# A hybrid streaming encoder step on eight cores: sixteen constant products, squares among the key blocks, and a last norm scaled by ScalarE

## The chip, the cores and the metric

The kernel runs on the 8 cores of one Trainium2 chip. Each core has its own TensorE (matrix products), VectorE, ScalarE, GpSimd (POOL) and SyncE (SP, which here issues transfers and nothing else), which run their own instruction streams and meet at semaphores. Every core runs the same program on other data, with no traffic between cores. The metric is the device time of the slowest core, in microseconds (us). Smaller is better.

## The reference, cut to what matters

One inference step of a two-layer trunk for two request groups: a prompt of 512 frames and a running stream of 64 frames, each frame 1024 wide. The second layer attends over the keys and values computed once after the first.

```python
def trunk(x, ...):
    # layer 0
    a, c, n, m = mlstm_layer(x, g_mix_norm[0], w_mlstm_in[0], ...)   # q, k, v, o and gates = rmsnorm(x) @ w_in
    x = x + a
    f, conv_rows = conv_ffn(x, ...); x = x + f                       # 1024 -> 2 x 2816 -> 1024
    kv = rmsnorm(x, g_kv_norm) @ w_kv
    # layer 1
    q = rmsnorm(x, g_mix_norm[1]) @ w_sb_q[0]
    x = x + stick_breaking_attention(q, k_all, v_all) @ w_sb_o[0]
    f, conv_rows = conv_ffn(x, ...); x = x + f
    y = rmsnorm(x, g_final)
    return y, c, n, m, conv_rows, k_new, v_new

def rmsnorm(x, g):
    return x * rsqrt(mean(x * x, axis=-1) + 1e-6) * g
```

Everything is float32. The kernel splits the operands of the large products into a high and a low part (float32r) and sums three products for each.

## The kernel before, in words

**Tiling.** Each core computes 128 final tokens (W) and, for the first layer's memory, the keys, values and gates of the 512 tokens (NT) that end with them. x stands transposed in SBUF, as KT = 8 pieces of 128 channels by 512 tokens. Weights arrive as blocks of 128 by 1024 floats (512 KB) in the 13 slots of `wraw`; SP issues them in the order in which TensorE uses them, each when the block 13 places before is used up. `RUNS` lists the passes; the first two (`FAST_RUNS`), one of kind A (layer 0, keys) and one of kind B (layer 1), are what these inputs need. The others run only if a flag, which the attention of pass B computes, says so. `both_paths` (lines 533 to 542) is the frame of every engine: the two passes, a wait for the flag, a load of it into a register of the engine's sequencer (line 539), and a branch (line 540) around the long path.

**The start (pass A, `run_a`).** SP issues the norm weights `gain` (4 KB, line 574), then the first piece of x (576), the first half of the first key block (577), the second piece of x, the other half, and then pairs of x in turn with key blocks 1 to 3. Meanwhile TensorE runs WARM = 12 products of a constant 128 by 128 tile with itself (line 1026). For each piece m, ScalarE writes `gain * x` in float32r into `xhl` (line 1140) and VectorE the rest that this lost (line 1466). A weight block is split in the same way: ScalarE rounds it into `whi` (line 1053, halves 1064), VectorE subtracts into `wlo` (line 1340, halves 1352). After pieces 1, 3 and 5 (`SPLIT_AT`) both engines split one block, after piece 7 the fourth. ScalarE waits for `gain_loaded` before all of this, and so does VectorE. TensorE multiplies block by block, 24 products of 512 columns for each (lines 786 to 788), once the block and the pieces are split.

The root of the mean square of x comes from another chain: behind the fourth split ScalarE squares the eight raw pieces (line 1151) into a ring `sq0` of 3 tiles; VectorE adds them up in `rstd_t` (line 1461, seven additions), each of which frees a tile of the ring; ahead of the fourth key block TensorE multiplies the sum with a constant matrix (line 802), which waits for the last addition.

**The end (pass B, `run_b`).** The last matrix products finish the two banks of y, 512 columns each, one after the other. ScalarE takes the squares of each with their sum (line 1307), then the logarithm and the exponential for the root (1310, 1311). VectorE multiplies the first bank with the final norm weights into `xy` (1733), refines the root (1736 to 1741), and signals `y_root`. Then ScalarE scales the first half, out of `xy` (1313), while VectorE scales the second straight from its bank with the weights (1745). SP waits for each half and stores it (line 603). Only behind this do ScalarE and VectorE come to the flag of lines 538 to 540. Line 327 stands for the frame around the engines' programs: at the end each engine drains, and all meet before the program ends.

Of the kernel before, what the change touches and what calls it, by code (L numbers as in the profile page):

```python
# [77 lines left out]
WARM = 12  # L78
# [246 lines left out]
def build(nc, A, O):  # L325
    ctx = ExitStack()
    with ctx:
# [135 lines left out]
        y_ready = [sem(f"y_ready{c}") for c in range(2)]  # L463
# [69 lines left out]
        def both_paths(eng, run):  # L533

            for r in range(FAST_RUNS):
                run(r)

            eng.wait_ge(flag_ready, 1)
            short = eng.value_load(flag[0:1, 0:1])
            with eng.If(short == 1):  # L540
                for r in range(FAST_RUNS, len(RUNS)):
                    run(r)


        @block.sync
        def _(dma):
# [10 lines left out]
            def run(r):  # L557
                kind, ws = RUNS[r]
                if kind == "A":
                    n = A_NO[r]  # L560
                    if r == FAST_RUNS:
                        for c in range(2):
                            dma.wait_ge(y_ready[c], 1)
# [9 lines left out]
                    if r == 0:  # L573
                        dma.dma_start(gain[:, :], A["par"][:, C_MIXA:C_MIXA + KT]).then_inc(gain_loaded, 16)
# [18 lines left out]
                else:  # L593
                    load_blocks(r, 0, NB)
                    if r >= FAST_RUNS:
                        for c in range(2):
                            dma.wait_ge(y_ready[c], B_NO[r] + 1)
# [3 lines left out]
            for c in range(2):  # L601
                dma.wait_ge(y_ready[c], 1)
# [434 lines left out]
        def _(act):  # L1037
# [93 lines left out]
            def run_a(r, ws):  # L1131
                b0, n = FIRST[r], A_NO[r]
                s0 = SPLIT[b0]
                stat = [None] + [NORMS.squares[r, k] for k in (1, 2)]
                for m in range(KT):
# [7 lines left out]
                    if m in SPLIT_AT:  # L1143
                        split_until(s0 + SPLIT_AT.index(m) + 1)
                split_until(s0 + 4)
                for m in range(KT):
                    if m >= NSQ0:
                        act.wait_ge(sq0_used, (KT - 1) * n + max(m - NSQ0, 1))
                    elif n and m == 0:
                        act.wait_ge(sq0_used, (KT - 1) * n)  # L1150
                    a(sq0[:, m % NSQ0, :], xraw[:, m, :], ACT.Square).then_inc(sq0_ready, 1)
# [90 lines left out]
            def run_b(r, general):  # L1242
# [59 lines left out]

                act.preload_act_table_set(LN_EXP)
# [7 lines left out]
                a(yst[:, 3:4], yst[:, 3:4], ACT.Exp, scale=-0.5).then_inc(y_raw, 1)  # L1311
                act.wait_ge(y_root, n + 1)
                a(y2[:, 0:512], xy[:, 0:512], ACT.Copy, scale=yst[:, 4:5]).then_inc(y_ready[0], 1)
# [4 lines left out]

            act.wait_ge(warm_ready, 1)
            a(nr[:, 0:1], neg_one[:, 0:1], ACT.Copy)  # L1320
            act.wait_ge(gain_loaded, 16)
            both_paths(act, run)
# [3 lines left out]
        def _(dve):  # L1326
# [125 lines left out]
            def run_a(r, ws):  # L1452
# [11 lines left out]
                for m in range(KT):  # L1464
# [5 lines left out]
                    if m in SPLIT_AT:  # L1470
                        split_until(s0 + SPLIT_AT.index(m) + 1)
                split_until(s0 + 4)
# [552 lines left out]
```

## Time and profile before

| | us |
|---|---|
| median of 3 runs | 433.46 (433.44 to 434.23) |
| the profiled execution | 430.75 |
| its spans, slowest to fastest core | 428.9 (core 7) to 426.0 |
| TensorE busy | 412.2 (96%) |
| VectorE busy | 271.6 (63%) |
| ScalarE busy | 233.2 (54%) |
| HBM, mean over the span | 259 GB/s |

A span goes from a core's first instruction to its last; what lies around it is in the time and not in the span. The profile shows the slowest core in full, and can be asked for the others. An instruction's idle time is that of its engine ahead of it, with what released it. Matmuls overlap, so their record lasts longer than their distance to the next one. TensorE's granted clock is given as a share of 2.4 GHz, so that 0.5 is 1.2 GHz.

### The profile page before, as it was taken

Reading aid. Unit: us, or ns where it says so; the run is one execution under the profiler, and the core shown is the slowest. Engines: PE = TensorE matmul, PEld = TensorE weight load, DVE = VectorE, ACT = ScalarE, POOL = GpSimd, SP = SyncE. Lnnn points to the kernel's source line nnn. Section 1 sums busy time; section 2 is a strip of 40 time slices with the busy share of each in tenths; the row PEclk is TensorE's granted clock in tenths of the full one; section 3 lists DMA queues with packets and bytes.
Section 4 is the critical chain, followed back from the end, with each engine's and each line's share of the span. In section 5 each row is a group of like instructions: output and inputs, shape, how many; then the busy total and the mean of one; then the engine's idle time right before and its main releaser. Section 6 shows DMA issues by size and latency. Waiting matters only on the chain.

```text
span 428.9 us, 5956 instructions; the slowest of 8 cores (426.0 to 428.9 us)
## 1 busy us (share of the span) xinstructions
PE 412.2 (96%) x2153; PEld 327.7 (76%) x2153; DVE 271.6 (63%) x517; ACT 233.2 (54%) x384; POOL 13.1 (3%) x32
## 2 busy tenths in 40 slices
PE   5999999999999989999999999999999999999993
PEld 5776878899989867777777599866997777777761
DVE  5755656014367699999997320135648999989962
ACT  3764445030535877667776361044668577776643
POOL 3200010000000000000000100000000000000000
PEclk9799999999999999999999999999999999999998
DMA  7999447043658998999999999987579899999921
GB/s 189 311 324 301 172 127 249 5 148 102 197 189 259 278 332 270 347 327 345 339 325 338 326 300 303 348 301 242 176 248 316 291 306 323 354 336 330 272 94 55
DMA packets 32484, 111.49 MB, mean 260 GB/s; under 512 B 3864, under 2 KB 5160, under 8 KB 32448
## 3 DMA queue, kind: packets, MB, share of 16 engines
q1 hardware_dynamic: 30848, 106.25, 76.1%
q0 software_dynamic: 1600, 4.79, 3.6%
q8 instruction: 19, 0.31, 0.3%
q14 instruction: 17, 0.14, 0.1%
HBM read 109.14 MB, written 1.89 MB: 259 GB/s over the span
## 4 chain that ended last, share of the span: by engine, by line
PE 85%; DMA 5%; DVE 4%; ACT 3%; issue 1%; SPq 0%; ACTq 0%; DVEq 0%
PE banks L663 17%; PE banks L726 8%; PE banks L705 7%; PE banks L707 7%; PE banks L706 7%; PE banks L786 6%; PE banks L787 5%; PE banks L788 5%; DMA wraw<-in_down 3%; PE banks L688 3%; PE banks L728 2%; PE banks L730 2%; PE banks L715 2%; PE banks L729 2%; ACT whi L1053 2%; PE banks L901 2%
## 5 line engine op out<-in xcount | busy, mean ns | idle before, releaser
L1340 DVE TENSOR_TENSOR wlo<-wraw,whi 128x1024 fp32r<-128x1024 f32 x121 | 144.7, 1221 | 19.4 <-ACT whi L1053 16.1
L1053 ACT ACTIVATE whi<-wraw 128x1024 fp32r<-128x1024 f32 x121 | 126.4, 1052 | 41.6 <-PE banks L707 38.6
L705 PE MATMUL banks<-whi,xf 128*128 128x512 f32 x176 | 77.1, 438 | 0.4 <-DVE wlo L1340 0.4
L707 PE MATMUL banks<-whi,xf 128*128 128x512 f32 x176 | 69.7, 396 | 0.0
L706 PE MATMUL banks<-wlo,xf 128*128 128x512 f32 x176 | 69.7, 396 | 0.0
L786 PE MATMUL banks<-whi,xhl 128*128 128x512 f32 x96 | 39.8, 414 | 3.4 <-DVE wlo L1352 3.4
L705 PEld LDWEIGHTS banks<-whi,xf 128*128 128x128 f32 x176 | 33.2, 188 | 11.9 <-issue 5.1
L726 PE MATMUL banks<-wraw,hid 128*128 128x512 f32 x88 | 41.9, 593 | 0.0
L706 PEld LDWEIGHTS banks<-wlo,xf 128*128 128x128 f32 x176 | 33.2, 189 | 10.7 <-issue 3.8
L707 PEld LDWEIGHTS banks<-whi,xf 128*128 128x128 f32 x176 | 33.1, 188 | 8.1
L787 PE MATMUL banks<-wlo,xhl 128*128 128x512 f32 x96 | 38.8, 405 | 0.0
L788 PE MATMUL banks<-whi,xhl 128*128 128x512 f32 x96 | 38.8, 404 | 0.0
L663 PE MATMUL banks<-xn,wraw 128*128 128x128 f32 x256 | 29.2, 275 | 0.0
L663 PEld LDWEIGHTS banks<-xn,wraw 128*128 128x128 f32 x256 | 29.1, 192 | 0.1
L786 PEld LDWEIGHTS banks<-whi,xhl 128*128 128x128 f32 x96 | 18.6, 194 | 8.4 <-issue 3.8
L726 PEld LDWEIGHTS banks<-wraw,hid 128*128 128x128 f32 x88 | 15.3, 190 | 9.7 <-issue 9.1
L787 PEld LDWEIGHTS banks<-wlo,xhl 128*128 128x128 f32 x96 | 18.7, 195 | 4.7 <-issue 0.2
L788 PEld LDWEIGHTS banks<-whi,xhl 128*128 128x128 f32 x96 | 18.6, 194 | 4.7
L1104 ACT ACTIVATE gel<-acc,par 128x128 f32<-128x128 f32 x44 | 15.0, 389 | 12.5 <-DVE acc L1420 12.5
L728 PE MATMUL banks<-whi,hb 128*128 128x512 f32 x44 | 19.9, 451 | 1.2 <-DVE wlo L1340 0.7
L1114 ACT ACTIVATE tok<-banks,rstd 128x512 f32<-128x512 f32 x22 | 15.1, 685 | 5.6 <-PE banks L707 5.5
L730 PE MATMUL banks<-whi,hb 128*128 128x512 f32 x44 | 17.6, 399 | 0.0
(228 smaller groups left out, 539.1 us busy)
## 6 DMA issues: line engine op xcount, KB each, us to landing
wraw<-in_up SPq DMA_DIRECT2D x88, 512.0 KB, 8.1
wraw<-in_down SPq DMA_DIRECT2D x44, 512.0 KB, 10.3
wraw<-in_wv SPq DMA_DIRECT2D x8, 512.0 KB, 22.3
wraw<-in_wo SPq DMA_DIRECT2D x8, 512.0 KB, 4.8
wraw<-in_wout SPq DMA_DIRECT2D x8, 512.0 KB, 4.4
wraw<-in_wka SPq DMA_DIRECT2D x8, 512.0 KB, 11.7
wraw<-in_wqb SPq DMA_DIRECT2D x8, 512.0 KB, 11.5
wraw<-in_wva SPq DMA_DIRECT2D x8, 512.0 KB, 10.1
```

Source lines behind the costliest of these rows:

```text
L663: ins = mm(out, wraw[:, b % NRAW, k * P:(k + 1) * P], src[:, k0 + k, :], start=(first and k == 0), stop=(last and k == n - 1))
L705: mm(out, xf[:, i, 0, :], hi, start=(i == 0), stop=False)
L706: mm(out, xf[:, i, 0, :], lo, start=False, stop=False)
L707: ins = mm(out, xf[:, i, 1, :], hi, start=False, stop=(i == KT - 1))
L726: return mm(y[c], hid[:, g % 3, 1, :], wraw[:, b % NRAW, cols], start=False, stop=(f == FT - 1))
L728: mm(y[c], hb[:, g % 3, 0, :], hi, start=first, stop=False)
L730: return mm(y[c], hb[:, g % 3, 1, :], hi, start=False, stop=False)
L786: mm(outs[t], xhl[:, k, 0, toks], hi, start=(k == 0), stop=False)
L787: mm(outs[t], xhl[:, k, 0, toks], lo, start=False, stop=False)
L788: ins = mm(outs[t], xhl[:, k, 1, toks], hi, start=False, stop=(k == KT - 1))
L1053: a(whi[:, s % NSP, :], wraw[:, c % NRAW, :], ACT.Copy).then_inc(w_high, 1)
L1340: v.tensor_tensor(wlo[:, s % NSP, :], wraw[:, c % NRAW, :], fb(whi[:, s % NSP, :]), ALU.subtract).then_inc(w_split, 1)
```

## The change

Six edits:

- WARM is 16: TensorE runs four more constant products ahead of its work.
- The transfer of `gain` is issued by ScalarE, as its first instruction, and no longer by SP ahead of the first piece of x.
- ScalarE squares pieces 0, 1 and 2 after the splits that follow pieces 1, 3 and 5, and pieces 3 to 7 behind the fourth split as before. VectorE adds the first two squares after its low part of piece 7, ahead of the fourth split, and the other six behind it.
- ScalarE's and VectorE's part of the last norm is a function `finish`, which `both_paths` calls behind the load of the flag; the branch stays behind it.
- VectorE multiplies the second bank of y with the weights into `xy` too, ahead of its wait for `y_raw`; it no longer scales anything.
- ScalarE scales both halves, one after the other, and SP waits for one semaphore's counts.

```diff
-WARM = 12
+WARM = 16
-        def both_paths(eng, run):
+        def both_paths(eng, run, finish=None):
             for r in range(FAST_RUNS):
                 run(r)
             eng.wait_ge(flag_ready, 1)
             short = eng.value_load(flag[0:1, 0:1])
+            if finish is not None:
+                finish(FAST_RUNS - 1)
             with eng.If(short == 1):
                 for r in range(FAST_RUNS, len(RUNS)):
                     run(r)
+                if finish is not None:
+                    finish(len(RUNS) - 1)
@@ SP
-                    if r == 0:
-                        dma.dma_start(gain[:, :], A["par"][:, C_MIXA:C_MIXA + KT]).then_inc(gain_loaded, 16)
...
             for c in range(2):
-                dma.wait_ge(y_ready[c], 1)
+                dma.wait_ge(y_ready, c + 1)
                 dma.dma_start(O["y"][:, c * 512:(c + 1) * 512], y2[:, c * 512:(c + 1) * 512]).then_inc(y_stored, 16)
@@ ScalarE, run_a
+                def stream_square(m):
+                    if m >= NSQ0:
+                        act.wait_ge(sq0_used, (KT - 1) * n + max(m - NSQ0, 1))
+                    elif n and m == 0:
+                        act.wait_ge(sq0_used, (KT - 1) * n)
+                    a(sq0[:, m % NSQ0, :], xraw[:, m, :], ACT.Square).then_inc(sq0_ready, 1)
+
                 for m in range(KT):
...
                     if m in SPLIT_AT:
                         split_until(s0 + SPLIT_AT.index(m) + 1)
+                        stream_square(SPLIT_AT.index(m))
                 split_until(s0 + 4)
-                for m in range(KT):
-                    if m >= NSQ0:
-                        act.wait_ge(sq0_used, (KT - 1) * n + max(m - NSQ0, 1))
-                    elif n and m == 0:
-                        act.wait_ge(sq0_used, (KT - 1) * n)
-                    a(sq0[:, m % NSQ0, :], xraw[:, m, :], ACT.Square).then_inc(sq0_ready, 1)
+                for m in range(NSQ0, KT):
+                    stream_square(m)
@@ ScalarE, the last norm
+            def finish(r):
+                n = B_NO[r]
                 act.preload_act_table_set(LN_EXP)
...
                 a(yst[:, 3:4], yst[:, 3:4], ACT.Exp, scale=-0.5).then_inc(y_raw, 1)
+                for c in range(2):
+                    copied(act, USE[r, "y", c])
                 act.wait_ge(y_root, n + 1)
-                a(y2[:, 0:512], xy[:, 0:512], ACT.Copy, scale=yst[:, 4:5]).then_inc(y_ready[0], 1)
+                for c in range(2):
+                    cols = slice(c * 512, (c + 1) * 512)
+                    a(y2[:, cols], xy[:, cols], ACT.Copy, scale=yst[:, 4:5]).then_inc(y_ready, 1)
...
+            act.dma_start(gain[:, :], A["par"][:, C_MIXA:C_MIXA + KT]).then_inc(gain_loaded, 16)
             act.wait_ge(warm_ready, 1)
             a(nr[:, 0:1], neg_one[:, 0:1], ACT.Copy)
             act.wait_ge(gain_loaded, 16)
-            both_paths(act, run)
+            both_paths(act, run, finish)
@@ VectorE, run_a
                     if m in SPLIT_AT:
                         split_until(s0 + SPLIT_AT.index(m) + 1)
+                    if m == KT - 1:
+                        add_squares(1)
                 split_until(s0 + 4)
-                for m in range(1, KT):
+                for m in range(2, KT):
                     add_squares(m)
@@ VectorE, the last norm
                 own.link(v.tensor_scalar(yst[:, 5:6], yst[:, 5:6], -0.5, None, ALU.mult))
+                freed(v.tensor_tensor(xy[:, 512:D], bank(second), gfin[:, 512:D], ALU.mult), second)
                 dve.wait_ge(y_raw, n + 1)
                 own.link(v.tensor_scalar(yst[:, 6:7], yst[:, 3:4], yst[:, 3:4], yst[:, 5:6], ALU.mult, ALU.mult))
                 v.scalar_tensor_tensor(out=yst[:, 4:5], in0=yst[:, 6:7], scalar=1.5, in1=yst[:, 3:4], op0=ALU.add, op1=ALU.mult
                                        ).then_inc(y_root, 1)
-                copied(dve, first)
-                dve.wait_ge(y_root, n + 1)
-                freed(v.scalar_tensor_tensor(out=y2[:, 512:D], in0=bank(second), scalar=yst[:, 4:5], in1=gfin[:, 512:D], op0=ALU.mult,
-                                             op1=ALU.mult), second)
-                copied(dve, second)
-                dve.sem_inc(y_ready[1], 1)
```

## Rows read from the trace of the kernel before

**Rows 1.** The page: its head, and the chain by engine (section 4).
```profile
span 428.9 us, 5956 instructions; the slowest of 8 cores (426.0 to 428.9 us)
...
PE 85%; DMA 5%; DVE 4%; ACT 3%; issue 1%; SPq 0%; ACTq 0%; DVEq 0%
```

**Rows 2.** Spans and granted clocks of the cores, core 1 and core 2.
```profile
core 1: 427.6 us, clock 0.994
core 2: 427.1 us, clock 0.991
```

**Rows 3.** Timeline, core 7, start: start us, us, engine, line, operation [idle before <-releaser].
```profile
0.81 0.39 SPq L574 DMA_DIRECT2D gain<-in_par  x1
...
1.25 0.42 SPq L576 DMA_DIRECT2D xraw<-in_x_now  x1
...
1.63 4.63 PE L1026 MATMUL banks<-neg_one 128*128 128x128 f32 x24 [1.63 <-DVE banks L1754]
...
6.68 0.72 ACT L1140 ACTIVATE xhl<-xraw,gain 128x512 fp32r<-128x512 f32 x1 [4.38 <-DMA xraw<-in_x_now]
...
9.66 0.76 PE L786 MATMUL banks<-whi,xhl 128*128 128x512 f32 x1 [3.40 <-DVE wlo L1352]
```

**Rows 4.** The chain that ended last, core 7: start us, us, what; two products.
```profile
15.12 0.43 PE banks L786
...
15.80 0.23 PE banks L788
```

**Rows 5.** Busy time by stretch, core 7: after POOL stands the granted clock.
```profile
8.00:10.00 2.00, 0.34 (x1) 0.37 (x2) 1.28 (x3) 1.71 (x3) 0.00 (x0) 0.66 1.04 408
```

**Rows 6.** TensorE's timeline on cores 2, 1 and 4, in this order.
```profile
8.67 0.47 PE L786 MATMUL banks<-whi,xhl 128*128 128x512 f32 x1 [1.81 <-DVE wlo L1352]
...
15.58 0.50 PE L786 MATMUL banks<-whi,xhl 128*128 128x512 f32 x1 [1.82 <-DVE wlo L1340]
...
8.37 0.47 PE L786 MATMUL banks<-whi,xhl 128*128 128x512 f32 x1 [1.72 <-DVE wlo L1352]
```

**Rows 7.** Timelines of TensorE, ScalarE and VectorE on core 5.
```profile
27.41 1.10 PE L802 MATMUL banks<-rstd_t,mean_d 128*128 128x512 f32 x2 [0.73 <-DVE rstd_t L1461]
...
19.54 1.06 ACT L1053 ACTIVATE whi<-wraw 128x1024 fp32r<-128x1024 f32 x1 [1.09 <-DMA wraw<-in_wk]
...
22.58 4.68 DVE L1461 TENSOR_TENSOR rstd_t<-rstd_t,sq 128x512 f32<-128x512 f32 x6
```

**Rows 8.** Timeline of the end, core 7.
```profile
420.14 0.60 ACT L1307 ACTIVATE ysq<-banks 128x512 f32<-128x512 f32 x1 [1.07 <-PE banks L726]
...
421.01 0.68 DVE L1733 TENSOR_TENSOR xy<-banks,gfin 128x512 f32<-128x512 f32 x1
...
423.11 0.27 DVE L1740 TENSOR_SCALAR yst<-yst 128x1 f32<-128x1 f32 x1 [0.27 <-ACT yst L1311]
...
423.62 0.72 ACT L1313 ACTIVATE y<-xy,yst 128x512 f32<-128x512 f32 x1 [0.61 <-DVE yst L1741]
...
424.36 0.90 SPq L603 DMA_DIRECT2D out_y<-y  x2
```

**Rows 9.** Sequencer instructions of lines 539, 540, 327, core 7: duration ns, then start us.
```profile
L539 DVEq TENSOR_LOAD <-flag x1: 542/542/542, 424.6 to 424.6; - x1
...
L540 DVEq COMPARE_BRANCH  x1: 72/72/72, 425.2 to 425.2; - x1
...
L327 SPq DRAIN  x1: 7/7/7, 427.6 to 427.6; - x1
L327 DVEq DRAIN  x1: 27/27/27, 428.7 to 428.7; - x1
```

**Rows 10.** SP's waits at the end: core 7, then core 1 (us, times, longest).
```profile
SPq L327 <- PEq L327: 1.3, 1, 1.3
...
SPq L327 <- PEq L327: 0.2, 1, 0.2
```

**Rows 11.** DMA issues of the first 30 us, core 7: KB, us to landing.
```profile
slack<-in_slack POOLq DMA_DIRECT2D x1, 0.5 KB, 8.7
```

More of the change, by code:

```diff
@@ L462, in build @@
         flag_ready, y_stat, y_raw, y_root = sem("flag_ready"), sem("y_stat"), sem("y_raw"), sem("y_root")
-        y_ready = [sem(f"y_ready{c}") for c in range(2)]
+        y_ready = sem("y_ready")
         y_squared = sem("y_squared")
@@ L561, in run @@
                     if r == FAST_RUNS:
-                        for c in range(2):
-                            dma.wait_ge(y_ready[c], 1)
+                        dma.wait_ge(y_ready, 2)
                         dma.wait_ge(k_stored, 2 * 16)
@@ L595, in run @@
                     if r >= FAST_RUNS:
-                        for c in range(2):
-                            dma.wait_ge(y_ready[c], B_NO[r] + 1)
+                        dma.wait_ge(y_ready, 2 * B_NO[r] + 2)
             both_paths(dma, run)
             for c in range(2):
-                dma.wait_ge(y_ready[c], 1)
+                dma.wait_ge(y_ready, c + 1)
                 dma.dma_start(O["y"][:, c * 512:(c + 1) * 512], y2[:, c * 512:(c + 1) * 512]).then_inc(y_stored, 16)
@@ L1729, in run_b, with finish @@
                 dve.wait_ge(gfin_loaded, 16 * (n + 1))
+            def finish(r):
+                n = B_NO[r]
                 first, second = USE[r, "y", 0], USE[r, "y", 1]
@@ L1756, in _ @@
             dve.wait_ge(gain_loaded, 16)
-            both_paths(dve, run)
+            both_paths(dve, run, finish)
         @block.gpsimd
```

## The prediction

> **What bounds the kernel now.** I read first the page's chain, TensorE for 85% of the span [rows 1]: a change beside TensorE's work is worth nothing unless it moves the first product or the end. The middle is untouched, so I read the start and the tail, and on more than one core, since the time is that of the slowest. Core 7 is the slowest at 428.9 us, core 1 next at 427.6, the other six lie between 426.0 and 427.1 [rows 1, 2].
>
> The start, on core 7's timeline: TensorE runs its constant products from 1.63 to 6.26, then idles 3.40 us until the first real product at 9.66, because the first piece of x reaches ScalarE only at 6.68 [rows 3]. In the chain of waits its products then stand 0.43 us apart up to 15.5 and 0.23 us from there on [rows 4]. The granted clock says why: 0.66 in the stretch from 8 to 10 us, so it fell to the 1.2 GHz level at 8.65 [rows 5] and rose to 2.4 GHz at 15.5. In the low stretch core 7 did 5.84 / 0.427 = 13.7 products that take 3.2 us at the high level: 2.65 us lost. Core 2 fell too, after idling 1.81 us ahead of its first product; core 1 fell elsewhere, after 1.82 us of waiting for the second key block; core 4 idled 1.72 us and did not fall, nor did the other four, with less [rows 6]. Six cores, all but 1 and 7, later wait 0.22 to 0.73 us (core 5 the most) at line 802, where TensorE averages the squares of x, for VectorE's last addition [rows 7]. What is lost ahead of line 802 stays lost: from there to the end of the span the eight cores take 398.8 to 399.7 us.
>
> The tail: the page does not say what ends the span, so I read the sequencers' rows by source line. SP's last drain, behind the landing of both stores of y, is at 427.6, but VectorE's is at 428.7: behind its half of y it loads the flag at 424.6 (0.54 us), branches at 425.2, and its next instruction comes 3.5 us later [rows 9]. SP waits 1.3 us for the others on core 7, and 0.2 us on core 1, where the store landed late [rows 10]. So on core 7 VectorE's flag and branch end the kernel, not the store. The Trainium skill, page "Runtime: NRT & Kernel Launch", section "Instruction fetch mechanics", says that a taken branch to a page that is not at hand stalls until its target is fetched; the 3.5 us agree. By it the stall itself cannot be saved here, only begun earlier.
>
> **The change part by part.** The sum is made against the profiled execution, 430.75 us, which is its slowest span plus 1.85. The median of the runs, 433.46, is 2.7 above it, so I carry the difference over, not the level.
>
> Norm weights on ScalarE's queue. SP issues the first x at 0.81 instead of 1.25 [rows 3], and all its transfers move 0.44 us ahead; POOL's stay. ScalarE issues the small one in about the same 0.39 us ahead of its table load, and waits until 6.68 anyway. If the latency of x is fixed, the first product comes 0.44 us earlier; if the rate of the first transfers sets it, not at all. I take -0.44, as x and the half block behind it land in order of issue.
>
> Four more constant products. Twelve took 4.63 us on core 7, mostly at the low level, 0.39 us each, and half of that at the high one: 0.8 us more on core 7, which was fast by then, up to 1.6 elsewhere. TensorE is then busy until 7.1 and idles until 9.22, 2.1 us instead of 3.40. Does that hold the clock? When it fell at 8.65 TensorE had been idle for 2.4 us; now it would be 1.55, less than the 1.72 of core 4, which kept it. But 2.1 in all is over core 2's 1.81. So on core 7 the part is worth between 0 and -2.65; I take -2.65, by core 4's row. On the earliest cores (first product at 7.65) the constant products would end at 7.9 and push the first one by up to 0.65 us; these cores wait for data as long before 16 us, which hides it.
>
> Three squares among the key blocks. ScalarE's squares 0 to 2 move from behind the fourth split into its waits for data, 1.09 us ahead of that split on core 5. VectorE does the first of its seven additions ahead of the fourth split, where it waits too; they follow each other in 0.78 us (six in 4.68), so the sum is ready 0.78 us earlier [rows 7]. That takes the wait at line 802: -0.22 to -0.73 on six cores, 0 on core 1. Core 7 would come to line 802 at 29.2 - 3.1 = 26.1, and its sum at 25.8. If the cover were gone the addition would delay the fourth split by 0.7 us; TensorE needs that block some 5 us later.
>
> Flag ahead of the last norm, ScalarE scales all of y. The flag load of ScalarE goes into the 1.07 us that it waits for the last products, VectorE's into a longer wait: free. VectorE's product of the second half (0.68 us, as the first) now stands ahead of its wait for the root. VectorE was free at 422.84, so the root's first step starts at about 423.55 instead of 423.11, +0.44. ScalarE scales one half until 424.34 + 0.44 = 424.78 and the other until 0.6 to 0.72 later, 425.43. SP's second issue was at 424.81, 0.45 behind the first [rows 8]; it is now +0.62. VectorE no longer scales y nor loads the flag at the end: it branches at about 424.1, and by its 3.5 us drains at 427.6. The end passes to SP: 427.6 + 0.62 = 428.2 against VectorE's 428.7, -0.47 on core 7. The same reckoning gives -0.37 to -0.57 on the four cores where SP waits 1.2 to 1.4 us, +0.33 on cores 0 and 6 (0.5), +0.63 on core 1 (0.2). What is late next is the landing of the second store.
>
> **The sum.** Core 7: 428.9 - 0.44 - 2.65 - 0.47 = 425.3. The six others: 425.0 to 425.9. Core 1, if it still falls to the low clock at the second block: 427.6 - 0.44, with the tail at +0.63 (its own late store) or -0.47 (a usual one), 427.8 or 426.7. The slowest core is at about 427.25, 1.65 below 428.9. On the median: 433.46 - 1.65 = 431.8.
>
> **The rivals.** (A) The clock is kept at both places on every core. Core 1 came to line 802 about 1.4 us later than at the high clock; 427.8 - 1.4 = 426.4 is then the slowest, 2.5 below: 431.0. For it: one core of eight fell there. Against: eight cores have eight chances each time. (B) The four products do not hold the clock where x comes late. Starting 0.44 us earlier at the low level saves 0.2 us, the tail 0.47: 428.2, or 432.8. For it: core 2 fell with less idle time. (C) Slower: the norm weights land late on their new queue, and ScalarE, VectorE and TensorE stand behind them. As SP's first transfer they took 1.7 us; POOL's small ones, issued beside moving x, took 5.3, 6.0 and 7.2 us on core 7, one a little later 8.7 [rows 11]. A landing at L gives the first product at L + 2.4 (copy and its low part, the half block's low part): with 7.2, L is 8.0 and the first product at 10.4, 0.75 late; with 8.7, 2.25 late. Less the tail's 0.47: 433.7 to 435.2, say 434.6. It decides from L = 7.7 on. The Trainium skill, page "DMA: Bandwidth & Descriptors", section "Issuing engines are not separate DMA queues", says that transfers of several issuers interleave on the same engines and only issue time is saved. By it the 0.44 us is real, and this is the way in for a late landing; no row of before shows ScalarE's queue. (D) The store lands as late on the slowest core as on core 1 in every run, so the tail costs 0.63 instead of being between: 432.3, and 433.9 along with B.
>
> **How the numbers follow.** Chances: forecast 0.40, A 0.25, B 0.19, C 0.07, D 0.09. About 0.2% (0.87 us) is what a measurement of this kernel tells from no change, so faster means under 432.6. The forecast, A, and over half of D are faster, of B next to nothing: 0.70. The rest of B and D, and C near its lower end, is within: 0.21. The rest of C, and other costs of a tail with both bounds against it: 0.09. The range reaches from A less 0.7 us of tail (its bounds are 1.1 apart) to B with the tail's other end: 430.3 to 433.7.
>
> **What would show it.** Right: SP's first x issued at 0.81 and the first product about 0.4 us earlier; constant products to 7.1 or beyond and no stretch at 1.2 GHz ahead of 15 us on any core; no wait at line 802; the second half of y ending about 1.0 us later after the last product; VectorE's drain ahead of SP's, and SP's own wait at its last line down to 0.2 us. Wrong: a granted clock near 0.5 between 8 and 15 us; ScalarE's first copy released by the weights and not by x; or ScalarE's drain behind SP's, as its branch now stands behind two activations. The forecast fails most easily in the clock, which hangs on when each core's data come.

## The result, and the profile after

| | before | after |
|---|---|---|
| median, us | 433.85 (433.44 to 434.24, 4 runs) | 430.11 (429.87 to 448.92, 4 runs) |
| the profiled execution, us | 430.75 | 430.0 |
| its spans, us | 428.9 to 426.0 | 428.2 to 424.3 |

The 448.92 is one execution in which two cores of one die had a lower granted clock (0.92) than the others; the ratio leaves it out. The ratio is 0.9912, with a 95% interval from 0.9893 to 0.9932. The forecast was 431.8, from 430.3 to 433.7: the kernel came out 1.7 us under it and 0.2 us under the range. The sum was made on the profiled execution of before; the two profiled executions lie only 0.75 us apart, where the sum had 1.65. So the two measures miss on opposite sides. In the medians of larger comparisons, below, the gain was 2.4, 2.7 and 2.2 us, and by their ratios 1.6, 2.4 and 2.1.

The page after, its head, the queue that is new, and the chain by engine. They answer to [rows 1]:

```profile
span 428.2 us, 5971 instructions; the slowest of 8 cores (424.3 to 428.2 us)
...
q10 hardware_dynamic: 144, 0.00, 0.0%
...
PE 83%; DMA 6%; DVE 4%; ACT 3%; issue 2%; SPq 1%; ACTq 0%; DVEq 0%
```

TensorE still makes up most of the chain, 83% where it was 85%. Spans and granted clocks of four cores, as in [rows 2]:

```profile
core 0: 428.2 us, clock 0.994
...
core 3: 425.8 us, clock 0.996
...
core 5: 426.6 us, clock 0.991
core 6: 427.0 us, clock 0.992
```

Core 0 is now the slowest. Its start, in the timeline of [rows 3] (lines of the changed kernel):

```profile
0.81 0.41 ACTq L1330 DMA_DIRECT2D gain<-in_par  x1
...
0.81 0.39 SPq L577 DMA_DIRECT2D xraw<-in_x_now  x1
...
1.63 6.37 PE L1026 MATMUL banks<-neg_one 128*128 128x128 f32 x32 [1.63 <-DVE banks L1765]
...
4.96 0.72 ACT L1148 ACTIVATE xhl<-xraw,gain 128x512 fp32r<-128x512 f32 x1 [2.22 <-DMA gain<-in_par]
...
7.86 0.47 PE L786 MATMUL banks<-whi,xhl 128*128 128x512 f32 x1
```

SP's first x is issued at 0.81, as forecast. But ScalarE's first copy is now released by the norm weights, not by x, and so it is on all eight cores. The constant products run until 8.00 by their record, and the first real product follows without a wait. On other cores it does wait. ScalarE's first copy on core 3, then TensorE's first product on cores 3 and 5:

```profile
6.82 0.72 ACT L1148 ACTIVATE xhl<-xraw,gain 128x512 fp32r<-128x512 f32 x1 [4.08 <-DMA gain<-in_par]
...
9.95 0.47 PE L786 MATMUL banks<-whi,xhl 128*128 128x512 f32 x1 [2.61 <-DVE wlo L1364]
...
9.76 0.74 PE L786 MATMUL banks<-whi,xhl 128*128 128x512 f32 x1 [2.06 <-DVE wlo L1364]
```

The weights land 3.5 to 6.3 us after their issue at 0.81, by the start of the copy that they release (4.32 on core 7, 7.14 on core 6). As SP's first transfer before they took 1.6 to 2.6 us on the eight cores. The first product comes at 8.78 us in the mean of the eight cores, where it came at 8.41 before. Each of these two means is of one execution, and the experiments will show that they do not stand for the rest. Core 3 idled 2.61 us and kept its clock; core 5 idled 2.06 us and lost it. TensorE's busy time and clock in stretches of 2 us, as in [rows 5], on core 0 and then core 5:

```profile
16.00:18.00 2.00, 2.00 (x8) 1.59 (x9) 1.85 (x3) 1.91 (x4) 0.00 (x0) 0.81 0.97 294
18.00:20.00 2.00, 2.00 (x6) 1.61 (x5) 1.90 (x4) 1.42 (x3) 1.86 (x5) 0.50 0.94 320
20.00:22.00 2.00, 2.00 (x9) 1.57 (x8) 1.77 (x3) 1.89 (x3) 0.76 (x1) 0.84 0.99 368
...
10.00:12.00 2.00, 2.00 (x5) 1.53 (x5) 1.11 (x2) 1.56 (x4) 0.00 (x0) 0.50 1.07 313
```

Core 0 came through the start at 2.4 GHz. It next waited 1.9 us ahead of line 786, until 15.89, and its clock fell to 1.2 GHz between 16 and 18 us. What it lost is (0.19 + 0.50 + 0.16) x 2 = 1.7 us. What TensorE waits for on core 0, over the span (us in total, times, longest):

```profile
PE banks L715 <- ACT tok L1114: 2.5, 4, 1.5
PE banks L786 <- DVE wlo L1352: 1.9, 1, 1.9
```

The wait at line 715 (TensorE turns the last block of tokens, for which ScalarE has first to split the last down block) was 1.1 to 1.8 us before, and is 2.5 on core 0 now. Keep it in mind: the prediction does not speak of it. Line 802 by itself, on core 1, what ended its idle time (us, times):

```profile
  DVE rstd_t L1473: 0.7, 1
```

Cores 2 and 7 wait 0.3 and 0.2 us there, the other five not at all.

The end on core 0, in the timeline of [rows 8]:

```profile
421.96 0.60 ACT L1314 ACTIVATE ysq<-banks 128x512 f32<-128x512 f32 x1 [0.86 <-PE banks L726]
...
423.15 0.69 DVE L1755 TENSOR_TENSOR xy<-banks,gfin 128x512 f32<-128x512 f32 x1
423.76 0.26 DVE L1757 TENSOR_SCALAR yst<-yst 128x1 f32<-128x1 f32 x1
...
424.33 1.33 ACT L1324 ACTIVATE y<-xy,yst 128x512 f32<-128x512 f32 x2 [1.06 <-DVE yst L1758]
425.08 0.96 SPq L603 DMA_DIRECT2D out_y<-y  x2
```

The sequencers' rows, as in [rows 9]:

```profile
L542 DVEq COMPARE_BRANCH  x1: 72/72/72, 424.1 to 424.1; - x1
...
L327 DVEq DRAIN  x1: 61/61/61, 426.9 to 426.9; - x1
L327 ACTq DRAIN  x1: 98/98/98, 427.0 to 427.0; - x1
...
L327 SPq DRAIN  x1: 7/7/7, 428.0 to 428.0; - x1
```

SP's waits, as in [rows 10]:

```profile
SPq L327 <- DMA out_y<-y: 1.7, 1, 1.7
...
SPq L327 <- PEq L327: 0.2, 1, 0.2
```

This is the order forecast: the branch at 424.1, both drains ahead of SP's, SP's own wait at 0.2 us. What was not forecast is the wait for the stores, 1.7 us here and up to 1.9 on the other cores, where it was 2.2 to 2.6 before: the halves are now ready 0.67 us apart (half of 1.33), where the issues stood 0.45 apart before. From the start of the last square to the end of the span the eight cores take 6.2 to 6.6 us, before 6.8 to 7.5.

### The profile page after: what moved, and what is told of

Its sections match the earlier page's. It is cut to its first block, busy times and chain, and to the rows that moved or that the text cites. A ratio compares the mean times of both kernels' runs of the same rounds, so it can differ in the third digit from the quotient of the medians.

```text
span 428.2 us, 5971 instructions; the slowest of 8 cores (424.3 to 428.2 us)
## 1 busy us (share of the span) xinstructions
PE 413.2 (97%) x2161; PEld 328.6 (77%) x2161; DVE 271.2 (63%) x517; ACT 233.7 (55%) x385; POOL 13.1 (3%) x32
## 4 chain that ended last, share of the span: by engine, by line
PE 83%; DMA 6%; DVE 4%; ACT 3%; issue 2%; SPq 1%; ACTq 0%; DVEq 0%
PE banks L663 17%; PE banks L726 8%; PE banks L705 7%; PE banks L707 7%; PE banks L706 7%; PE banks L786 5%; PE banks L788 5%; PE banks L787 5%; DMA wraw<-in_down 3%; PE banks L688 3%; DMA wraw<-in_wk 2%; ACT whi L1053 2%; PE banks L728 2%; PE banks L730 2%; PE banks L715 2%; PE banks L729 2%
## 5 line engine op out<-in xcount | busy, mean ns | idle before, releaser
L706 PEld LDWEIGHTS banks<-wlo,xf 128*128 128x128 f32 x176 | 33.2, 189 | 10.7 <-issue 3.8
L730 PE MATMUL banks<-whi,hb 128*128 128x512 f32 x44 | 17.6, 399 | 0.0
```

The lines of the kernel that those rows point to most:

```text
L706: mm(out, xf[:, i, 0, :], lo, start=False, stop=False)
L730: return mm(y[c], hb[:, g % 3, 1, :], hi, start=False, stop=False)
```

## The experiments

Every kernel was timed beside the kernel before on the same chip and the same occasion. The level of the kernel before differs between occasions (medians 430.9, 433.5, 430.9, 430.2 and 430.6), so numbers are set against each other within one occasion, and where they are not, the text says so. The time is set by one core of eight and scatters by 1 to 3 us. So I also give the mean span over all cores and executions; a difference of two such means has a standard error of 0.1 to 0.2 us. The low share is the share of core spans whose mean granted clock is under 0.9935.

**One part at a time.** First the constant products.

```diff
-WARM = 12
+WARM = 16
```

> The kernel before with 16 constant products in place of 12, and nothing else. Clock theory (most of the 3.7 us is the low clock at the start of the slowest core): 1.5 to 2.7 us less than before, and no core at a granted 0.5 ahead of its fourteenth product. Rival, the tail theory (the time came mostly from the end, on all cores): within 0.4 us of before. Third theory, the first products come earlier by the moved transfer: 0 here.

Measured: 430.31 against 430.93, ratio 0.9998 [0.9978, 1.0018]. The low share falls from 0.61 to 0.16, yet the mean span only from 427.44 to 427.36, less than its standard error of 0.19. The clock theory with its 1.5 to 2.7 us is refuted as a cause by itself. TensorE on core 3 tells where the gain went:

```profile
10.22 0.47 PE L786 MATMUL banks<-whi,xhl 128*128 128x512 f32 x1 [3.17 <-DVE wlo L1352]
28.95 1.10 PE L802 MATMUL banks<-rstd_t,mean_d 128*128 128x512 f32 x2 [1.50 <-DVE rstd_t L1461]
```

It idled 3.17 us ahead of its first product, nearly as long as core 7 before [rows 3], and kept 2.4 GHz. Then it waited 1.50 us at line 802, where core 7 before had not waited at all. TensorE is early, and the squares of x are not. The profiled execution, 435.46 us, shows a second thing. On its core 7 (span 433.7) the clock is 1.00 up to 414 us. Then ScalarE splits the last down block, and TensorE goes on:

```profile
413.19 1.06 ACT L1053 ACTIVATE whi<-wraw 128x1024 fp32r<-128x1024 f32 x1 [2.19 <-DMA wraw<-in_down]
...
414.88 1.11 PE L715 MATMUL banks<-ident,tok 128*128 128x128 f32 x4 [4.19 <-ACT tok L1114]
```

The chain in which it hangs:

```profile
395.53 17.64 DMA wraw<-in_down
```

The transfers issued from 380 us on, with KB and median us to landing, on this core and then on core 1, which waits for no block:

```profile
wraw<-in_down SPq DMA_DIRECT2D x7, 512.0 KB, 17.1
...
gfin<-in_g_final POOLq DMA_DIRECT2D x1, 512.0 KB, 12.1
...
wraw<-in_down SPq DMA_DIRECT2D x6, 512.0 KB, 11.9
...
gfin<-in_g_final POOLq DMA_DIRECT2D x1, 512.0 KB, 10.7
```

And four stretches of 2 us behind it, with the granted clock as in [rows 5]:

```profile
414.00:416.00 2.00, 1.12 (x5) 1.12 (x6) 0.29 (x1) 1.02 (x3) 0.00 (x0) 0.54 0.00 0
416.00:418.00 2.00, 2.00 (x3) 0.80 (x3) 1.90 (x8) 0.00 (x0) 0.54 (x1) 0.50 0.00 0
418.00:420.00 2.00, 2.00 (x4) 1.00 (x3) 1.58 (x3) 0.96 (x3) 0.00 (x0) 0.50 0.06 23
420.00:422.00 2.00, 2.00 (x6) 1.21 (x5) 0.29 (x1) 1.33 (x2) 0.00 (x0) 0.75 0.01 4
```

The last down block is issued at 395.5 and needs 17.6 us, beside the final norm weights `gfin` (512 KB), which POOL issues at 396.7. TensorE idles 4.19 us, and its clock falls to 1.2 GHz. That takes another 2 x (0.46 + 0.50 + 0.50 + 0.25) = 3.4 us, of which 0.4 falls into the idle time. The kernel before issues `gfin` at the same point (398.3 in its profile), without this wait in its profiled execution. So does core 1 here, and its blocks are in time. On the late cores the blocks were slow before `gfin` was issued: the down blocks of the stretch from 340 to 370 us took 10.7 us on core 7 and 14.3 on core 0 (which waited 2.7 us), against 9.5 on core 1. `gfin` comes on top of what differs from core to core.

**The norm weights alone.**

```diff
-                    if r == 0:
-                        dma.dma_start(gain[:, :], A["par"][:, C_MIXA:C_MIXA + KT]).then_inc(gain_loaded, 16)
@@ ScalarE
+            act.dma_start(gain[:, :], A["par"][:, C_MIXA:C_MIXA + KT]).then_inc(gain_loaded, 16)
```

> The kernel before with the norm weights issued by ScalarE, and nothing else. If the start of x alone sets the first product: 0.4 us less. If the weights land later than on SP's queue and ScalarE waits for them (4 to 6 us after issue, as in the changed kernel): the copy of the first piece is released by the weights on most cores, and the time is between -0.4 and +0.4, since the half key block is later still.

Measured: 430.45, ratio 0.9994 [0.9978, 1.0009]; mean span 427.29, that is -0.15, with a standard error of 0.09. The weights release the first copy on all eight cores of its profile, but they do not make the first product late: it comes at 7.62 us in the mean of the cores. TensorE then waits at the next blocks. On core 4, the first product and the next wait:

```profile
6.50 0.47 PE L784 MATMUL banks<-whi,xhl 128*128 128x512 f32 x1
...
11.58 0.50 PE L784 MATMUL banks<-whi,xhl 128*128 128x512 f32 x1 [2.04 <-DVE wlo L1351]
```

Between the first product and line 802 the eight cores wait 1.41 us in the mean, in the profile of before 0.86 and in that of its control, below, 0.26. One profile is one execution, and the start scatters. In ten profiles with the weights on SP's queue the first product comes at 8.76 us in the mean, in ten with them on ScalarE's at 8.37, with a standard error of 0.16 for the difference. With twelve constant products it is 8.67 against 8.25, with sixteen 8.90 against 8.42. These versions differ in other edits and chips too, so 0.4 to 0.5 us earlier is the best reading and not a sharp one. What can be said is that the late landing of the weights does not make the first product later. The profiles of this part alone show the gain going into the waits for the next key blocks.

**The squares alone.**

```diff
                     if m in SPLIT_AT:
                         split_until(s0 + SPLIT_AT.index(m) + 1)
+                        stream_square(SPLIT_AT.index(m))
...
-                for m in range(KT):
+                for m in range(NSQ0, KT):
...
+                    if m == KT - 1:
+                        add_squares(1)
                 split_until(s0 + 4)
-                for m in range(1, KT):
+                for m in range(2, KT):
                     add_squares(m)
```

> The kernel before with three squares among the key blocks, and nothing else. By the sum: 0.2 to 0.7 us less on cores that keep their clock, 0 on a core that loses it. If the slowest core of a usual run is one that loses the clock: within 0.2 us of before. If not: 0.3 to 0.7 us less.

Measured: 430.48, ratio 0.9997 [0.998, 1.0014]; mean span 427.14, -0.30 with a standard error of 0.13, and the low share stays at 0.56. No core of its profile waits at line 802.

**The tail alone** (flag ahead, ScalarE scales all of y). The diff leaves out VectorE's and SP's parts, which are those of the change.

```diff
-        def both_paths(eng, run):
+        def both_paths(eng, run, finish=None):
...
             short = eng.value_load(flag[0:1, 0:1])
+            if finish is not None:
+                finish(FAST_RUNS - 1)
...
-                a(y2[:, 0:512], xy[:, 0:512], ACT.Copy, scale=yst[:, 4:5]).then_inc(y_ready[0], 1)
+                for c in range(2):
+                    cols = slice(c * 512, (c + 1) * 512)
+                    a(y2[:, cols], xy[:, cols], ACT.Copy, scale=yst[:, 4:5]).then_inc(y_ready, 1)
```

> The kernel before with the flag loaded ahead of the last norm and ScalarE scaling both halves, and nothing else. Recorded sum: -0.5 us on most cores, +0.3 to +0.6 where the store lands late. By the trace of the changed kernel (from ScalarE's second square of y to the end of the span 6.2 to 6.5 us, against 6.8 to 7.5 before): -0.8 to -0.9 on all cores. Rival: the tail carries most of the whole change, -2 or more.

Measured: 430.25, ratio 0.9992 [0.9974, 1.0011]; mean span 426.58, -0.86, with a standard error of 0.12. It is the largest single part on the mean core, and the median of the slowest core hardly shows it. The slowest spans average 428.7, against 429.2.

**The whole, and each part undone.** The changed kernel, on another chip:

> The changed kernel again, beside many more executions of the kernel before. If the 3.7 us of the first comparison are the change: 3.7 us less again. If a part of them was the level of the four executions of before in that comparison (433.4 to 434.2, while 35 later ones have a median of 430.9): 1.3 to 1.7 us less, near the recorded sum and near the total of the four single edits on the mean of all cores (-0.1, -0.15, -0.3, -0.9).

Measured: 431.1 against 433.54, ratio 0.9962 [0.9939, 0.9984]; mean span 426.80 against 428.49; low share 0.26 against 0.78. The mean saves 1.69, with a standard error of 0.19; the sum of the four parts alone is 1.39, with one of about 0.3. The kernel before has here 34 executions from 430.3 to 436.6, with one in three below 432.5. Core 5 is the slowest of the profile:

```profile
PE banks L715 <- ACT tok L1114: 3.7, 4, 2.6
```

Six of its eight cores wait 1.8 to 3.7 us in all there: the late down block again. Now the constant products undone:

```diff
-WARM = 16
+WARM = 12
```

> The changed kernel with 12 constant products again. If the four products matter only together with the earlier squares: 0.5 to 1.0 us more than the changed kernel on the mean of the cores, with over half of the cores losing the clock (one in six with 16). If the gain of the clock is spent waiting for data whatever the squares do: within 0.2 us of it.

Measured: 431.46, ratio 0.9979 [0.9955, 1.0003]; mean span +0.19 on the whole change, with a standard error of 0.23, low share 0.52. The clock is lost more often again, but the cost of 0.5 to 1.0 us is not seen; the rival's 0.2 fits better, and neither is settled.

The issue of the norm weights back on SP, ahead of the first x:

```diff
+                    if r == 0:
+                        dma.dma_start(gain[:, :], A["par"][:, C_MIXA:C_MIXA + KT]).then_inc(gain_loaded, 16)
                         dma.dma_start(xraw[:, 0, :], A["x_now"][0, :, 0, :]).then_inc(x_first, 16)
```

> The changed kernel with the norm weights on SP's queue again. If the moved transfer gives its 0.44 us: 0.4 us more than the changed kernel. If ScalarE's wait for late weights takes it back: within 0.2 us, and the first copy is released by x.

Measured: 431.51, ratio 0.9955 [0.993, 0.9981]; mean span 426.75, the same as with it on ScalarE within a standard error of 0.23.

All squares back behind the fourth split:

```diff
-                        stream_square(SPLIT_AT.index(m))
...
-                for m in range(NSQ0, KT):
+                for m in range(KT):
                     stream_square(m)
```

> The changed kernel with all eight squares behind the fourth split again. By the sum: 0.5 to 0.8 us more than the changed kernel on cores that keep the clock, with a wait of that size at line 802 for the last addition. Rival (the squares only cost ScalarE time among the key blocks): equal or less.

Measured: 431.6, ratio 0.9967 [0.994, 0.9994]; mean span 427.18, +0.38 with a standard error of 0.20. Its low share is 0.14, so the clock is kept without the squares, and the time is lost at line 802: seven of the eight cores of its profile wait there, 0.5 to 1.3 us.

**The late down block.** POOL waits for `conv_ready` ahead of the issue of `gfin`. Without that wait it goes out as soon as the last attention block is copied, at 316.0 us in one profile and not at 396.7, where no down block is near its due time. `gfin` has no other user by then.

```diff
                 copied(pool, USE[r, "ob", KT - 1])
-                pool.wait_ge(conv_ready, g_base(r) + LATE)
                 pool.dma_start(gfin[:, :], A["g_final"].broadcast_to([P, D])).then_inc(gfin_loaded, 16)
```

On the kernel before:

> The kernel before with the final norm weights (512 KB on POOL's queue) issued right behind the last attention block, not 80 us later beside the last weight blocks. Theory of the end (the slowest core of a usual run is one on which the last weight block lands late, TensorE waits up to 4 us for it and then runs its last products at 1.2 GHz; the norm weights share the transfer engines with it): 1.5 to 3 us less, and no wait over 1 us at the last transposes. Rival (the start decides the slowest core): within 0.3 us of before.

Measured: 429.75 against 430.88, ratio 0.9965 [0.9946, 0.9985]. That is 1.1 us, less than the 1.5 to 3 expected, and more than the rival's 0.3. On the changed kernel:

> The changed kernel with the same move of the final norm weights. Theory of the end: 1 to 3 us below the changed kernel (3 to 5 us below before), since with the end freed the gains of the start reach the slowest core. Rival: equal to the changed kernel.

Measured: 427.25 (426.89 to 428.41), ratio 0.9912 [0.988, 0.9943]; mean span 424.66 against 427.41, -2.75. It is 3.6 us below before; the changed kernel itself was not run on this occasion. What TensorE waits for on core 0:

```profile
PE banks L715 <- ACT tok L1114: 1.1, 3, 0.4
```

The transfers issued from 370 us on:

```profile
wraw<-in_down SPq DMA_DIRECT2D x10, 512.0 KB, 10.1
```

On all eight cores of both profiles the wait is 1.1 us: the lateness is gone, and no span of the two is above 428.0 us. The same holds for the three later versions with the earlier `gfin`: 40 cores of 40 at 1.1 us. Their down blocks issued from 391 to 402 us take 9.1 to 12.8 us in the median of a core. In three profiles with `gfin` at its old place (the sixteen products alone, and the changed kernel on two chips) they take 11.4 to 17.3.

**The two parts of the tail, and products with squares**, on the same occasion. The flag alone, with VectorE still scaling the second half (its edit is the `finish` half of the tail's diff):

> The kernel before with the flag loaded ahead of the last norm; VectorE still scales the second half. VectorE's branch comes 0.7 us earlier, behind its half of y: 0.6 to 0.9 us less on all cores, so the flag is the whole gain of the tail and ScalarE's second half only moves the store. Rival (only both together move VectorE's end enough): under 0.3 us.

Measured: 430.54, ratio 0.9989 [0.9964, 1.0013]; mean span 426.92 against 427.41, -0.49, a little under the 0.6 to 0.9 expected. So the flag is over half of the tail's 0.86, and ScalarE's second half the rest (0.37, with a standard error of 0.19, by the difference of two occasions on one chip). Sixteen products with the moved squares (the edits of the first and third experiment):

> The kernel before with 16 constant products and the three early squares, nothing else. If the clock's gain was spent at line 802 with 16 products alone: mean of the cores 0.6 to 1.0 us below before, more than the two alone (0.1 and 0.3). If it is spent elsewhere: 0.3 to 0.4, the plain sum.

Measured: 429.96, ratio 0.9967 [0.9946, 0.9987]; mean span 426.41, -1.00, where the parts alone gave -0.08 and -0.30 on another occasion on the same chip. The 0.62 us more have a standard error of 0.27. The low share is 0.10. On its slowest core, core 7 (430.0 us), no wait at line 802 is left, and this is:

```profile
PE banks L715 <- ACT tok L1114: 3.0, 4, 2.0
```

**Repeats, and the earlier `gfin` with a part undone.** The changed kernel again, on a third chip, and the kernel before as its own control:

> The changed kernel once more. If the gain is the sum of parts that reach every core: mean of the cores 1.3 to 1.7 us below before, whatever the level of before. The slowest core moves by as much on an occasion on which last blocks land early for both (before near 430.9: 1.3 to 1.7 less), and by 2 or more where they land late (before near 433.5).

> The kernel before, unchanged, timed against itself: a ratio of 1 within its interval, which shows what such a comparison can tell. Its trace: a wait over 1 us for the last down block on its slowest core if the theory of the end holds, a low clock at the start if that of the start does.

Measured: changed 427.5 (427.19 to 428.62) against 430.23, ratio 0.9944 [0.9929, 0.9959]; control 430.08, ratio 1.0001 [0.9992, 1.001]. Mean spans 424.75 for the changed kernel and 426.88 for the control, against 426.95; low shares 0.02 and 0.53. The mean saves 2.20, more than the 1.3 to 1.7 expected. The control shows that a comparison on this occasion resolves 0.1%; the intervals of the earlier ones are about twice as wide. The control's profile has no late down block (1.1 to 1.5 us at line 715), and six of its cores lose the clock ahead of line 802, its slowest (core 5, 427.9 us) among them. In that execution it is the start that sets the slowest core, not the end. In the changed kernel's profile only two cores waited over 1.2 us at line 715 (1.4 and 1.7), and its level is 3.6 us below that on the second chip. Then the earlier `gfin` with WARM at 12, and with the norm weights on SP:

> The changed kernel with early final norm weights and 12 constant products. If 16 products keep the clock on cores that would otherwise lose it, and the squares let the gain through: 0.5 to 1.2 us more than full_gf (427.25), with about half of the cores losing the clock in place of one in twenty. If the clock's gain is spent waiting for x and the key blocks: within 0.3 us of it.

> The changed kernel with early final norm weights and the norm weights on SP's queue again. If the move is worth the 0.44 us of the sum: 0.4 us more than full_gf. If x and the first half block come no earlier, or ScalarE waits for the weights instead: within 0.2 us.

Measured: 428.8, ratio 0.9963 [0.9951, 0.9975], mean span 424.98, with a low share of 0.44; and 428.2, ratio 0.9953 [0.994, 0.9966], mean span 424.77, with a low share of 0.15. The full version of the earlier `gfin` was not run on this occasion, so each is set against the kernel before of its own occasion. With twelve products the mean saves 1.97 and with the weights on SP 2.18, where the full version saves 2.75 on one chip and 2.66 on another (below). Across chips, that puts the four products at 0.7 to 0.8 us, and the moved weights at about 0.5. Both are more than on the second chip (0.19 and -0.05), so neither value is settled. Whether the lower clock on one core in seven comes from the weights' place is not settled by these few executions either.

**Side by side on a fourth chip**, the changed kernel and the one with the earlier `gfin`:

> The changed kernel itself, beside the version with the earlier final weights in the same call. Theory (what is left in the changed kernel's slowest core is, on some occasions, the last weight blocks that share their transfers with the final norm weights): ratio 0.991 to 0.995 to the kernel before; its slowest span, mean over its executions, is 0.5 to 1.5 us above the other version's, while the mean over all cores differs by 0.3 or less. Rival (the earlier weights gain nothing on top of the change, and its 0.9912 on chip 7 was that chip's level): both the same within 0.2 us.

> The changed kernel with the final norm weights issued about ten microseconds earlier, against the changed kernel in the same call. Theory: 0.5 to 1.5 us less, ratio 0.989 to 0.993 to the kernel before, total of TensorE's waits for the token copies 1.1 us on every core. Rival: same as the changed kernel within 0.2 us.

Measured: 428.47 (12 runs), ratio 0.9951 [0.9935, 0.9967]; and 427.04 (6 runs), ratio 0.9932 [0.9909, 0.9955], of 430.64. The slowest spans average 426.7 and 425.5, a difference of 1.2 with a standard error of 0.4; the means over all cores are 424.95 and 424.45. That is 0.50 apart, more than the 0.3 expected, so the average core gains too. `gfin` is issued some 80 us earlier, not the ten that the expectation says. All eight cores of its profile wait 1.1 us at line 715; of the changed kernel's, cores 0, 1 and 6 wait 1.9, 2.4 and 1.5. The version with the earlier `gfin` is below both kernels in its median, though the intervals of the two ratios overlap.

The mean of the changed kernel is 2.16 below before here, 2.20 on the third chip and 1.69 on the second. The parts that belong together add up to that: -1.00 (products with squares), -0.86 (tail) and -0.15 (weights), 2.01 in all.

## Why the prediction was right or wrong, point by point

**The level: the first step that failed.** The prediction says "I carry the difference over, not the level", and it takes the slowest core as decided by the clock ahead of line 802 and by the tail. The profiled execution was 2.7 us under the median, and no row of it held those 2.7 us, so a change in them could not be in the sum. Where the kernel before was profiled, TensorE waited at most 1.8 us at line 715. The second chip shows such a spread for it (430.3 to 436.6 us), with the changed kernel's executions from 429.9 to 431.6 and one at 433.8. Four executions of before, all of 433.4 or more, gave the measured difference of 3.7; the larger comparisons give 2.2 to 2.7. So a good 1 us of the miss is the level of those four, and that the median came out just under the range is in this part chance. That their slowest cores were late by the down block is argued and not shown: no execution of the kernel before at that level was profiled. The earlier `gfin` shows that this cost is there in both kernels, 1.1 us of before on one chip and 1.4 us of after on another. Why the changed kernel's executions spread less on the second chip stays open.

**The tail: the second, and the term of the sum that was mis-sized.** It was reckoned as -0.47 where SP waited long, +0.33 on two cores and +0.63 on core 1, between which the slowest core was taken at 427.25. In the mean of the eight cores that is -0.13. Alone it gave -0.86 on the mean core. The order of events was right to 0.2 us (branch 424.1, ScalarE's double scaling 1.33 us, drains ahead of SP's). One size decided: the stores let SP go 1.7 to 1.9 us after it began to wait and not 2.2 to 2.6. Another was off without deciding, as VectorE is no longer last: from its branch to its drain it takes 2.8 us on core 0 and not the 3.5 of [rows 9]. The bound against the change, a second store that lands late on core 1, did not occur. Put -0.86 in place of its terms, and core 1 comes to 427.6 - 0.44 - 0.86 = 426.3, 2.6 below 428.9, in line with 2.2 to 2.7. It gets there with a -0.44 whose worth the next point leaves open, so the agreement is partly luck.

**Norm weights: the first product right, its worth at the end not.** By the two profiled executions the first product came 0.37 us later; over ten profiles on either side it comes about 0.4 earlier, close to the 0.44. What failed is the step from there to the end of the span, where -0.44 was taken in full: TensorE meets the next key blocks that much too early. Alone the move gave -0.15 on the mean core, undone from the whole -0.05, and about 0.5 by a comparison across chips, so its worth lies between nothing and the forecast. The mechanism of rival C, weights that land late on their new queue, is on every core, at 4.3 to 7.1 us; C decides from 7.7 on, so its price never came due. The Trainium skill, page "DMA: Bandwidth & Descriptors", section "Issuing engines are not separate DMA queues", says that transfers of several issuers share the engines, and that only the issue time is saved. The trace agrees on the issue, with SP's first x 0.44 us earlier; the small transfer took 1.5 to 4.6 us longer to land than on the same core before.

**Sixteen products: the effect right, the measure wrong.** The clock is kept far more often (low share 0.61 to 0.16 alone, 0.78 to 0.26 in the whole). In the profiles of all versions, 42 of 72 cores lost it ahead of line 802 with twelve products, and 9 of 88 with sixteen. Such a core lost 1.7 or 3.4 us by the granted clock. But "by core 4's row" reads a threshold out of the length of the wait, and these runs show none: 3.17 us kept 2.4 GHz on one core, and 2.06 lost it on another. Nor is it kept at every place: core 0 fell at its wait at 15.9 us, core 5 at its first. So neither A (kept on every core) nor B (not held where x is late) is what happened, and the profile shows a mixture. The -2.65 of core 7 was the price of a lost clock, but TensorE alone cannot collect it. The prediction also put the twelve constant products "mostly at the low level"; the granted clock reads 1.00 over all of them on core 7, so that they ran at 1.2 GHz is not what its rows show.

**Squares: right in direction, too small in what they carry.** The sum took -0.22 to -0.73 on six cores; alone they gave -0.30 on the mean. That the kept clock depends on them was half seen (core 7's sum at 25.8 ahead of 26.1): with the products they give -1.00, 0.6 more than the parts. That the wait at line 802 goes on every core did not hold: 0.7 us is left on core 1, 0.3 and 0.2 on two others.

**Rival D** (a second store that lands late on the slowest core) did not occur: with the tail alone, the mean saves 0.86. The chance of "faster", 0.70, stood on the right side, by a sum whose terms were partly wrong and whose errors helped one another.

## What to carry to other kernels

The slowest core of eight is decided by whichever of several rare delays strikes. Look at every late wait on every core, and if the median of the runs lies 0.6% above the profiled execution, treat that gap as a cost of unknown cause that the change may touch, and widen the range by it. An early TensorE was worth nothing that could be measured until the side chain that it meets next was early too, so cost the two edits together. A profile is one execution: the mean start of the first product differs by up to 1.1 us between profiles of one start, so a shift of 0.4 us needs several of them. A large transfer that is needed only at the very end, such as 512 KB of norm weights, should be issued in a stretch where weight blocks land with time to spare, not beside the last ones.

## What was unexpected of the hardware

- TensorE's clock fell late in a busy kernel: after an idle of 4.19 us at 410.7 to 414.9, behind 400 us at 2.4 GHz, it was at 1.2 GHz for about 7 us and cost about 3 us on top of the wait.
- The same length of wait does not give the same clock: 3.17 and 2.61 us kept it, 2.06 and 1.9 lost it.
- A 4 KB transfer issued on ScalarE's queue at the same moment as SP's 256 KB landed 3.5 to 6.3 us later on the eight cores; as the first on SP's queue it took 1.6 to 2.6.
- Two stores of 256 KB let SP go 1.7 to 1.9 us after it began to wait, where the halves were ready 0.67 us apart, and 2.2 to 2.6 us where they were 0.45 apart.
- The stretch from VectorE's branch to its drain took 3.0 to 3.8 us on the eight cores before (3.5 on core 7) and 2.8 to 3.2 after. The Trainium skill, page "Runtime: NRT & Kernel Launch", section "Instruction fetch mechanics", puts such a stall down to the fetch of the target; no run here separates the fetch from the rest.
